# Decode rows ahead of the last block's feed-forward, and its gate by a sigmoid and a GpSimd product

## The diff under test

The decode rows' attention, recurrent group and feed-forward get earlier priorities (`DEC`, `EU0`, `EU1`, `ED0`), so that they come ahead of the last block's feed-forward. The last block's own first two rows are no longer among the 80 rows: the part of its convolution that comes from the two rows ahead of the block is kept in `HTP` (from the decode rows' pass, with zeros in the place of the block's own rows) and is added to the first two columns of each tile ("c3"). The last block's gate is computed by one Sigmoid with twice the scale, a plain product on GpSimd in place of VectorE's operation (`H_gp`), and a factor of 2 at the down projection's addition. Tiles of PSUM for the decode rows' feed-forward come from banks 4 to 7 (`ACC`) and no longer from all eight.

```diff
+    HTP = KRAW[:].rearrange("p a b -> p (a b)")[:, 0:88].rearrange("p (c w) -> p c w", w=2)
...
+        q.e.memset(HX2[:, :, 14:16], 0.0)
...
+    DEC, EU0, EU1, ED0 = 6.9, 7.6, 0.42, 8.03
...
@@ K_sp (decode attention), and so throughout K_* @@
-            yield 7.1 + 0.05 * g
+            yield DEC + 0.02 + 0.005 * g
...
@@ r_pri, decode rows of the recurrent group @@
-            return 7.02 + 0.01 * c + 0.01 * f
+            return 6.9 + 0.01 * c + 0.01 * f
...
     def e_pri(kind, a, b=0):
         if kind == "o":
-            return 7.85 + 0.01 * a
+            return DEC + 0.12 + 0.001 * a
         if kind == "u":
-            return 8.1 + 0.55 * a / 22.0
-        return 8.66 + 0.02 * a
+            return EU0 + EU1 * a / 22.0
+        return ED0 + 0.02 * a
...
@@ F_vec @@
+                    if k == NOWN - 1:
+                        i = q.e.scalar_tensor_tensor(out=y, in0=d, scalar=2.0, in1=y, op0=ALU.mult, op1=ALU.add)
+                    else:
+                        i = q.e.tensor_tensor(out=y, in0=d, in1=y, op=ALU.add)
...
+    def h_at(k, j):
+        return (G_pool if k == NOWN - 1 else G_dve).at("h", k, j)
...
@@ T_vec @@
+                if k == NOWN - 1:
+                    q.wait_ge(*E_dve.at("tp", j, isb))
+                    q.e.tensor_tensor(out=ac[:, 0:2], in0=ac[:, 0:2], in1=HTP[:, ch, :],
+                                      op=ALU.add).then_inc(*T_dve.mark("c3", k, j, isb))
+                    yield f_pri(k, "u", j)
...
@@ H_scalar @@
-            q.e.activation(out=GF[j % 2][:], in_=GF[j % 2][:], func=AF.Tanh,
-                           scale=GC1 * GC2).then_inc(*G_act.mark("th", k, j))
+            if k < NOWN - 1:
+                i = q.e.activation(out=GF[j % 2][:], in_=GF[j % 2][:], func=AF.Tanh, scale=GC1 * GC2)
+            else:
+                i = q.e.activation(out=GF[j % 2][:], in_=GF[j % 2][:], func=AF.Sigmoid, scale=2 * GC1 * GC2)
+            i.then_inc(*G_act.mark("th", k, j))
...
     def H_vec(q):
-        for k, j in UPS:
+        for k, j in UPS[:-NPAIR]:
...
+    def H_gp(q):
+        k = NOWN - 1
+        for j in range(NPAIR):
+            q.wait_ge(*F_pe.at("wf", WFI[k - 1, "d", 3, 5]))
+            if j < 8:
+                q.wait_ge(*W_xm.at(k, 2 + j // 4))
+                q.wait_ge(*F_dve.at("xf", k, 2 + j // 4))
+            q.wait_ge(*G_act.at("th", k, j))
+            q.wait_ge(*G_pool.at("ab", k, j))
+            q.e.tensor_tensor(out=HT[:, j, :], in0=GF[j % 2][:], in1=ACB[j % 2][:],
+                              op=ALU.mult).then_inc(*G_pool.mark("h", k, j))
             yield f_pri(k, "u", j)
...
@@ E_vec, after the third tap @@
+                q.wait_ge(*E_dve.at("t2", j, isb))
+                q.e.tensor_scalar(out=HTP[:, ch, :], in0=ACD[isb][:, 78:80], scalar1=CST[:, C_FCB + ch:C_FCB + ch + 1],
+                                  scalar2=None, op0=ALU.subtract).then_inc(*E_dve.mark("tp", j, isb))
+                yield e_pri("u", j)
...
@@ E_mm, for "eu", and so for "ed" @@
-                p = banks.take(q, ("eu", j, isb), ANY, [(E_act, ("u", j, isb))])
+                p = banks.take(q, ("eu", j, isb), ACC, [(E_act, ("u", j, isb))])
```

More of the change, by code:

```diff
@@ L147, in activation @@
         d = 0.095 + nfree(in_) / 1200.0 + 0.093 * ptr + (0.19 if accum_out is not None else 0.0)
-        t = 1 if func == AF.Sqrt else 2 if func == AF.Ln else 0 if func in (AF.Exp, AF.Tanh) else self.table
+        t = 1 if func == AF.Sqrt else 2 if func == AF.Ln else 0 if func in (AF.Exp, AF.Tanh) else 3 if func == AF.Sigmoid else self.table
         if t != self.table:
@@ L706, in K_sp @@
         q.e.dma_start(out=TABK[:64, 0, :], in_=tabs_d).then_inc(*L_tabk.mark(NBLK))
-        yield 7.0
+        yield DEC
         q.wait_ge(*K_dve.at("ckv", NTILE))
         q.e.dma_start(out=sckv_d, in_=CKV[0][:64, :]).then_inc(*W_ckv.mark(NTILE))
-        yield 7.05
+        yield DEC
         q.wait_ge(*K_pool.at("kr", NBLK))
         q.e.dma_start(out=skr_d, in_=KR[:64, 0, :]).then_inc(*W_pkr.mark(NBLK))
-        yield 7.05
+        yield DEC
         for g in range(16):
@@ L771, in K_scalar @@
             i.then_inc(*K_act.mark("che", g))
-            yield 7.1 + 0.04 * g
+            yield DEC + 0.02 + 0.004 * g
     def K_gp(q):
@@ L967, in K_vec @@
             i.then_inc(*K_dve.mark("otd", n))
-            yield 7.1 + 0.2 * n
+            yield DEC + 0.02 + 0.02 * n
     def K_mm(q):
@@ L1040, in K_mm @@
         i.then_inc(*K_pe.mark("kv", NTILE))
-        yield 7.03
+        yield DEC
         q.wait_ge(*K_pool.at("krb", NBLK))
@@ L1046, in K_mm @@
         q.e.transpose(PSB[p][:, 128:192], KRB[:64, 0, :], IDB[:64, :64]).then_inc(*K_pe.mark("dkt"))
-        yield 7.08
+        yield DEC
         q.wait_ge(*K_dve.at("fin", 0))
@@ L1256, in R_sp @@
         q.e.dma_start(out=src_o, in_=HRD).then_inc(*W_out.mark("src"))
-        yield 7.2
+        yield 6.95
     def R_scalar(q):
@@ L1319, in R_scalar @@
                        ).then_inc(*R_act.mark("gs", 64))
-        yield 7.1
+        yield 6.95
         q.wait_ge(*R_dve.at("g1", 64))
@@ L1692, in Fs_sp @@
         for k in range(NOWN):
-            for s in (0, 2, 3):
+            for s in (0, 2, 3) if k < NOWN - 1 else (2, 3):
                 n = 128 if s else 2
@@ L1699, in Fs_sp @@
             for s in range(4):
-                p0 = 2 if s == 0 else 0
+                p0 = 2 if s == 0 and k < NOWN - 1 else 0
                 q.wait_ge(*F_dve.at("y", k, s))
@@ L1722, in F_scalar @@
             q.wait_ge(*F_pe.at("ft", k, 3))
-            q.wait_ge(*G_dve.at("h", k, NPAIR - 1))
+            q.wait_ge(*h_at(k, NPAIR - 1))
             for s in range(4):
@@ L1742, in F_gp @@
                     yield f_pri(k, kind, 3, 1)
-                if kind == "o":
+                if kind == "o" and k < NOWN - 1:
                     q.wait_ge(*F_dve.at("x2", k, 0))
@@ L1785, in F_vec @@
                         q.wait_ge(*L_xm.at(k, "d", 3))
-                    elif n == 0:
+                    elif n == 0 and k < NOWN - 1:
                         q.wait_ge(*W_xm.at(k, 0))
                     q.wait_ge(*(F_pe.at("wf", WFI[k, "d", n, 5]) if pr else F_pe.at("d0", k, n)))
-                    q.e.tensor_tensor(out=y, in0=PS[banks.of("dn", k, n, pr)].rearrange("p (a n) -> p a n", a=2), in1=y,
-                                      op=ALU.add).then_inc(*F_dve.mark("yo", k, n, pr))
+                    d = PS[banks.of("dn", k, n, pr)].rearrange("p (a n) -> p a n", a=2)
+                    if k == NOWN - 1:
+                        i = q.e.scalar_tensor_tensor(out=y, in0=d, scalar=2.0, in1=y, op0=ALU.mult, op1=ALU.add)
+                    else:
+                        i = q.e.tensor_tensor(out=y, in0=d, in1=y, op=ALU.add)
+                    i.then_inc(*F_dve.mark("yo", k, n, pr))
                     yield f_pri(k, "d", n, 5)
@@ L1876, in T_scalar @@
                     if isb:
-                        q.wait_ge(*G_dve.at("h", *UPS[m - 2]))
+                        q.wait_ge(*h_at(*UPS[m - 2]))
                     else:
@@ L1912, in G_scalar @@
             if m >= 2:
-                q.wait_ge(*G_dve.at("h", *UPS[m - 2]))
-            q.wait_ge(*T_dve.at("c2", k, j, 0))
+                q.wait_ge(*h_at(*UPS[m - 2]))
+            q.wait_ge(*T_dve.at("c3" if k == NOWN - 1 else "c2", k, j, 0))
             q.e.activation(out=GF[j % 2][:], in_=ACA[j % 2][:], func=AF.Square).then_inc(*G_act.mark("sq", k, j))
@@ L2102, in E_sp @@
         q.e.dma_start(out=XD[0:ND, :], in_=xsh_d).then_inc(*L_xd.mark(1))
-        yield 7.5
+        yield DEC
         for i, x in enumerate(WEL):
@@ L2109, in E_sp @@
                 q.wait_ge(*E_dve.at("xnp"))
-                for k in range(NOWN):
+                for k in range(NOWN - 1):
                     q.wait_ge(*W_xm.at(k, 0))
@@ L2113, in E_sp @@
                                   ).then_inc(*L_xf.mark(k))
-                yield 8.1
+                yield DEC + 0.125
             w = NWR + i
@@ L2124, in E_sp @@
         q.e.dma_start(out=sfc_o, in_=SFO).then_inc(*W_out.mark("sfc"))
-        yield 8.7
+        yield ED0 + 0.05
         q.wait_ge(*E_dve.at("y"))
         q.e.dma_start(out=ys_d, in_=XD[0:64, :]).then_inc(*W_yd.mark("ys"))
-        for k in range(NOWN):
+        for k in range(NOWN - 1):
             q.e.dma_start(out=y_d[k * 512:k * 512 + 2, :], in_=XD[64 + 2 * k:66 + 2 * k, :]).then_inc(*W_yd.mark(k))
-        yield 8.9
+        yield ED0 + 0.1
     def E_scalar(q):
@@ L2137, in E_scalar @@
                      ).then_inc(*E_act.mark("cm", par))
-            yield 7.85
+            yield DEC + 0.12
         q.wait_ge(*K_pe.at("ft", 4))
@@ L2142, in E_scalar @@
                        accum_out=STD[:ND, 2:3]).then_inc(*E_act.mark("sq"))
-        yield 7.95
+        yield DEC + 0.125
         q.wait_ge(*R_dve.at("catd"))
@@ L2168, in E_scalar @@
                        accum_out=STD[:ND, 3:4]).then_inc(*E_act.mark("ysq"))
-        yield 8.85
+        yield ED0 + 0.09
     def E_gp(q):
```

(19 more changed lines are left out.)

42 lines of the change are left out of this document (22 added, 20 removed).

## The computation

```python
D_MODEL, FF_DIM, FF_CONV = 1024, 2816, 3

def layer(x, pos, past_ckv, past_krope, past_pos, h0, rg_buf, ff_buf, p):
    ...
    o_lat = mla_attend(q_lat, q_rope, all_ckv, all_krope, pos, k_pos)
    o_mla = jnp.einsum("bthr,rhv->bthv", o_lat, w_uv).reshape(b, t, MLA_WIDTH)
    ...
    o_rg = h.astype(x.dtype) * jax.nn.gelu(rg_gate)
    x = x + jnp.concatenate([o_mla, o_rg], axis=-1) @ w_out

    # gated ConvFFN
    up = rmsnorm(x, norm_ffn_g) @ w_ffn_up  # (B,T,2*FF_DIM)
    upc, new_ff_buf = causal_dwconv(up, ff_buf, w_ffn_conv, b_ffn_conv)
    x = x + (jax.nn.gelu(upc[..., :FF_DIM]) * upc[..., FF_DIM:]) @ w_ffn_down
    return x, c_kv, k_rope, h[:, -1].astype(h0.dtype), new_rg_buf, new_ff_buf
```

## Where the time went without the edit

| | |
|---|---|
| runs | 3106.17, 3182.8 and 3439.46 us (median 3182.8) |
| profiled execution | 3107.56 us; span of its slowest core 3106.5 us |
| spans of the cores | 3077.7 to 3106.5 us, granted clock 0.948 to 0.955 |
| busy: PE, DVE, ACT, POOL | 85%, 64%, 70%, 23% of the span |
| chain that ended last: PE, ACT, issue, DMA, DVE, POOL | 63%, 10%, 9%, 8%, 6%, 2% |

### Its profile

One profiled execution on the slowest core, in us unless ns is written; L12 is line 12 of the kernel. 1 busy time (PEld: TensorE's weight loads), 2 busy tenths in 40 slices (PEclk: granted clock), 3 DMA queues, 4 the chain that ended last, 5 costly groups with the idle time before them and its releaser, 6 DMA issues.

```text
span 3106.5 us, 57238 instructions; the slowest of 8 cores (3077.7 to 3106.5 us)
## 1 busy us (share of the span) xinstructions
PE 2652.8 (85%) x15504; PEld 1447.4 (47%) x15784; DVE 1978.0 (64%) x3207; ACT 2162.0 (70%) x3204; POOL 718.3 (23%) x1368
## 2 busy tenths in 40 slices
PE   3464777999899999999999999999999799997667
PEld 1222433464355445554465445654445454464336
DVE  2464778967876787568755777447753455523894
ACT  2353567756876897689867997679886698864442
POOL 4312333322222132212302122012210111201331
PEclk7777889999999999999999999999999999998888
DMA  9758787567456665675557565575555866565545
GB/s 172 137 125 135 159 169 161 164 167 198 138 153 186 174 171 155 166 204 164 156 153 216 147 178 150 149 215 149 157 147 118 217 162 158 143 170 177 151 134 185
DMA packets 342997, 507.04 MB, mean 163 GB/s; under 512 B 114272, under 2 KB 144800, under 8 KB 341984
## 3 DMA queue, kind: packets, MB, share of 16 engines
q1 hardware_dynamic: 324688, 474.42, 55.3%
q0 software_dynamic: 18000, 28.94, 7.5%
HBM read 475.39 MB, written 78.26 MB: 178 GB/s over the span
## 4 chain that ended last, share of the span: by engine, by line
PE 63%; ACT 10%; issue 9%; DMA 8%; DVE 6%; POOL 2%; SPq 1%; DVEq 0%; ACTq 0%; POOLq 0%; another core or an unknown queue 0%
PE PSA L1838 14%; PE PSA L1857 9%; PE PSA L1630 7%; PE PSA L1629 6%; PE PSA L1563 6%; PE PSA L1562 6%; ACT PT L1573 4%; PE PSA L1477 3%; PE PSA L1816 3%; DMA XT<-xp 2%; DMA kn_s<-KP 1%; PE PSA L979 1%; PE PSA L1502 1%; PE PSA L1197 1%; PE PSA L1179 1%
## 5 line engine op out<-in xcount | busy, mean ns | idle before, releaser
L1573 ACT ACTIVATE PT<-PSA 128x1024 bf16<-128x1024 f32 (+2 forms) x1152 | 1105.2, 989 | 332.5 <-PE PSA L1563 294.6
L1838 PE MATMUL PSA<-XN2T,WF 128*128 128x512 bf16 x2753 | 684.4, 387 | 39.2 <-ACT RA L2155 21.3
L1629 PE MATMUL PSA<-PT,VS 128*128 128x512 bf16 (+1 forms) x1054 | 396.0, 377 | 77.9 <-ACT PT L1573 56.5
L1563 PE MATMUL PSA<-QT,KX 128*128 128x512 bf16 (+2 forms) x1144 | 425.1, 372 | 29.3 <-ACT PT L1573 17.3
L1838 PEld LDWEIGHTS PSA<-XN2T,WF 128*128 128x128 bf16 x2816 | 274.6, 99 | 370.9 <-issue 77.2
L1562 PE MATMUL PSA<-QT,KX 128*128 128x512 bf16 (+1 forms) x1090 | 410.6, 377 | 37.9 <-ACT PT L1573 35.8
L1630 PE MATMUL PSA<-PT,VS 128*128 128x512 bf16 (+2 forms) x1145 | 424.3, 371 | 20.4 <-ACT PT L1573 13.1
L1928 POOL TENSOR_TENSOR ACB<-ACB,ACA 128x512 f32<-128x512 f32 x176 | 248.8, 1414 | 728.3 <-DVE ACB L1905 728.1
L1857 PE MATMUL PSA<-WF,HT 128*128 128x256 bf16 x2816 | 351.3, 274 | 9.4 <-DMA WF<-wdn_s 7.8
L1857 PEld LDWEIGHTS PSA<-WF,HT 128*128 128x128 bf16 x2816 | 274.8, 98 | 85.8 <-issue 12.9
L1629 PEld LDWEIGHTS PSA<-PT,VS 128*128 128x128 bf16 x1152 | 112.9, 98 | 258.0 <-issue 183.8
(11 more groups left out here) (309 smaller groups left out, 4157.2 us busy)
## 6 DMA issues: line engine op xcount, KB each, us to landing
WF<-wup_s SPq DMA_DIRECT2D x352, 256.0 KB, 3.1
VS<-vs_s SPq DMA_DIRECT2D x288, 256.0 KB, 3.6
WF<-wdn_s SPq DMA_DIRECT2D x160, 256.0 KB, 3.5
KX<-kn_s SPq DMA_DIRECT2D x288, 128.0 KB, 3.2
KX<-kr_s SPq DMA_DIRECT2D x288, 128.0 KB, 3.5
XT<-xp SPq DMA_DIRECT2D x64, 512.0 KB, 7.3
WR<-wrgx_s SPq DMA_DIRECT2D x68, 256.0 KB, 4.8
vs_s<-VX SPq DMA_DIRECT2D x64, 256.0 KB, 3.7
```

The costliest lines, as they stand in the source:

```text
L1563: q.e.matmul(PSP[p][:, n0:n0 + n1], KX[i % 3][:, (tt + 1) * 128:(tt + 2) * 128], QT[:, h, l1:512], start=True, stop=True).then_inc(*A_qk.m ...
L1573: q.e.activation(out=PT[m % 3][:, 0:n0 + n1], in_=PSP[banks.of("s", k, h, u)][:, 0:n0 + n1], func=AF.Exp, scale=SCALE).then_inc(*A_act.mar ...
L1629: q.e.matmul(PS[a][:, l0:512], VS[i % 3][:, tt, :], PT[m % 3][:, 0:n0], start=u == 0, stop=False)
L1838: i = q.e.matmul(PS[p], WF[w % 5][:, c * 128:(c + 1) * 128], XN2T[:, c, :], start=c == 0, stop=c == 7)
```

## Forecast, written ahead of the run

The prediction took VectorE to bound the last up projection and TensorE the attention ahead of it; 83 us saved less 26 us returned gave 57 us, from 3107.6 to about 3050 us, 8 times in 10 between 3018 and 3100.

## Measured

Run time went down by 1.0%.

The changed kernel takes 3080.65 us in the median of 6 runs (3069.91 to 3356.32), the kernel before 3148.86 us (3106.17 to 3439.46). The ratio is 0.9895 with a 95% interval of 0.9861 to 0.9929 (it leaves disturbed executions out, the medians don't): 1.05% or 33 us faster. The profiled execution took 3078.01 us, the span of its slowest core is 3077.0 us.

What follows compares the result with a forecast made beforehand.

Steps and rivals of the forecast that it cites:

- VectorE is the limit of the last up projection, and stays it: Last block's up projection: VectorE, busy 48.1 of 50 us, still paces barely at 3.94 us a pair, TensorE 3.5.
- Two two-column additions, estimated at 0.15 us each: Last up projection, VectorE: two small additions a pair at 0.15 us each, within 3.94 us a pair.
- GpSimd has 2.8 us a pair and is no limit: Last up projection: GpSimd has two products of about 1.4 us, 2.8 a pair, and does not limit.
- The up projection, 77 us saved by the sum: Last block's up projection: 22 pairs take 87 us where the stage lasted 164 us, saving 77 us.
- The down projection, 10 us less and 4 us for an exposed last gate: Last down projection: loses 88 decode matmuls of about 0.109 us, 10 us, less 4 us for the last gate, no longer hidden.
- The work comes back where TensorE is full: 24 us, and 2 us in the turn: Last block's attention takes 352 decode up matmuls at 0.068 us, 24 us; decode down products, mostly in the turn, cost 2 us.
- The sum: Last block's stages together: 83 us saved less 26 us coming back, a net gain of 57 us.
- The strongest way to no gain: Serial decode chain unfinished when last up projection begins, Tanh and Sigmoid alternating on ScalarE, attention held up: about 3110 us.

## Looking back

### Why the prediction was right in its direction and wrong in its size

The times below are of stretches of the last block, each the median of the eight cores of one profiled run: attention, up to the start of its last exponential; the turn, from there to the first matmul of the up projection; the up projection, to the first matmul of the down projection; and the down projection, to its last matmul. A pair is one of the 22 pairs of up tiles.

**The main cause of the gain, shown.** The decode rows' feed-forward left the last up projection, where VectorE is the limit, and went to a place where it costs less. With the gate left as it was and only the decode rows moved, the kernel has a ratio of 0.9887 (0.9854 to 0.992), as good as the whole change with 0.9895 (0.9861 to 0.9929); the up projection falls from 167.9 to 94.3 us. With the gate alone changed the kernel is slower, 1.0038 (1.001 to 1.0066). The move of the decode rows includes the separate addition for the first two columns and the other PSUM banks, which were not tried apart.

**"VectorE is the limit of the last up projection, and stays it."** Right but for the start. It was busy 48.1 of 50 us before and is 47.8 of 50 after, from 2950 to 3000 us. In the first 33 us of the new up projection the chain that ended last runs through TensorE.

**"Two two-column additions, estimated at 0.15 us each."** This step failed. One takes 0.15 us. The other takes 1.13 us in 19 of the 22 pairs, because it reads two SBUF tiles while GpSimd's gate product runs, and ends only with that product. With the addition written to read one SBUF and one PSUM operand it takes 0.21 us, also beside a running product, and the up projection falls from 100.7 to 91.8 us. The Trainium skill, "SBUF — State Buffer", section "Who interferes with whom", states the rule: "A DVE instruction with two SBUF inputs contends with a GpSimd instruction that reads SBUF", and the later one waits for the whole of the earlier. By that rule the case with two inputs waits and the one with one doesn't; the traces agree, with 1.13 and 0.21 us.

**"GpSimd has 2.8 us a pair and is no limit."** True as a sum and false as a conclusion. GpSimd is busy 30.6 of 50 us; what costs is not its load but whom its product holds up. Moving the gate's last operation there took 0.68 us a pair off VectorE and put 0.98 us of waiting on it. The difference of 0.30 us in 19 pairs makes 5.7 us, near what was measured: with the gate put back the up projection takes 94.3 us and not 100.7, and a steady pair 4.42 us and not 4.74.

**The up projection, 77 us saved by the sum.** Measured 67.2 us (167.9 to 100.7). Without the wait the stretch is 91.8 us, a saving of 76, so the wait accounts for 8.9 of the missing 10 us. That 76 meets 77 is partly luck: the prediction took the old stretch as 164 us, counted from a decode matmul 4 us after the first up matmul, and a pair as 3.94 us, where 4.18 was measured without the wait.

**The down projection, 10 us less and 4 us for an exposed last gate.** The number is right, 48.0 to 42.2 us, 5.8 saved against 6, and the terms are not. Only 58 of the 88 decode down matmuls lay in this stretch, 6.3 us at 0.109 each; the other 30 lay in the up projection. And TensorE's idle time in it hardly rose, from 1.0 to 1.2 us; the gap ahead of its first matmul grew by 1.1 us, and counts to the up projection. The two errors cancel: that is luck.

**"The work comes back where TensorE is full: 24 us, and 2 us in the turn."** This step failed in its mechanism, though its size was near: 29.5 us in attention and 5.0 in the turn, 34.5 against 26. Up to where the first decode up matmul stands, TensorE has done the same column time in both kernels (255 of 269 us on one core), and all of the lengthening comes after. The turn took in 62 of the 88 decode down matmuls. The sum took TensorE's load for the limit. But when seven of eight of those matmuls were left out, 21 us of work, attention shrank by 3.5 us only; when they were taken twice, 24 us of work, it grew by 10.3. So TensorE's load is one part of it, and another limit lies within a few microseconds. Four VectorE operations fewer in each decode pair left attention at 419.1 us against 418.2. With one of eight matmuls and these operations left out it took 412.4 us, and 411.6 us when ScalarE's decode operations no longer waited for VectorE either. So neither is the limit, and in that last kernel TensorE waited 0.9 of 140 us for a transfer, on one core. What is left is the alternation of scores, exponentials and products with V in an order that was planned ahead; that is argued, not shown, and the cause stays open. A busy share of 98.7% had been read as proof of one full engine, though a matmul of 512 columns is shown with 379 ns and follows the last one after about 215, so that short gaps don't appear in it.

**The sum.** -67.2 - 5.8 + 34.5 is -38.5 us, where -57 was forecast. Of the difference of 18.5 us, 9.8 lie in the up projection, nearly all of it the wait for GpSimd, and 8.5 in attention and turn. The runs show 33 us, by the slowest core; the cores come to the last block's attention at times that differ by up to 30 us within a run, so that the two needn't agree to a few microseconds.

**The strongest way to no gain.** It was a decode chain that isn't through when the last up projection begins, with Tanh and Sigmoid that alternate on ScalarE. The decode chain was through in time: on one core its last tap began at 2885.3 us, the output projection of the last block at 2888.2 and its first up matmul at 2920.7, so the change didn't put this to the test. With the gate alone changed they did alternate, and ScalarE loaded a table once in 170 us. The Trainium skill, "ScalarE: Activation LUTs", section "Table sets: the hidden batching unit", lists tanh beside sigmoid in one set, by which no load is due between them; the single load of 1.28 us in that trace agrees.

### What to carry to other kernels

Before an operation goes from VectorE to GpSimd, list what VectorE does meanwhile: each operation with two SBUF inputs, however small, can wait for the whole GpSimd instruction, and the profile shows that as a long duration and not as idle time. Two groups of the same line and shape with means of 984 and 150 ns are how one sees it. For the two-column addition an operand from PSUM took the wait away, 0.21 us in place of 1.13. One tile in SBUF is not always safe: with the gate alone moved, a multiply and add with constants on one tile took up to 1.32 us in place of 0.32. And a busy share near 100% on the matmul engine says that little fits in, not that it alone sets the length: leaving 21 us of its work out gave 3.5 us, and adding 24 us cost 10.3.

### What the runs showed of the hardware that was not expected

- A two-column addition of 0.15 us took 1.13 us beside a GpSimd product of 1.27 us that had started 0.15 us earlier, in all 17 pairs from 2950 us on.
- The wait goes the other way too: GpSimd's product of the halves took 1.59 us when VectorE's 0.68 us operation with two SBUF inputs had started 0.23 us before it, and 1.27 us when it had not.
- The kernel before already paid for it: its third decode tap over 16 columns took 0.61 us in the mean of 40, with 1.32 to 1.34 us for 14 of them and 0.22 to 0.23 for the others, and no third tap took over 0.29 us once they were moved away from the product.
- A first tap (VectorE's TENSOR_SCALAR, one tile in SBUF and constants) is held as well: with the gate alone changed the 88 of them took 34.0 us in place of 25.9 on one core.
- Tanh and Sigmoid alternated with one table load of 1.28 us between 2880 and 3050 us.
